# A two-layer encoder kernel: query factors, lambdas and copies of turned rows in another order

### What does this kernel compute?

```python
h = rms_norm(x, attn_norm_g[layer])
c_q, c_kv, k_rope, dq, dk, dv = jnp.split(h @ w_in[layer], splits, axis=-1)
o_a = mla_attention(c_q, c_kv, k_rope, positions, ...)   # low-rank q and kv, shared rotary key
o_b = diff_attention(dq, dk, dv, positions, ...)         # two softmax maps a head
g_a, g_b = jnp.split(jax.nn.sigmoid(h @ w_gate[layer]), 2, axis=-1)
merged = g_a * (o_a @ w_branch_a[layer]) + g_b * (o_b @ w_branch_b[layer])
x = x + merged @ w_out[layer]
h = rms_norm(x, ffn_norm_g[layer])
x = x + (swiglu(...) if layer % 2 == 0 else moe_swiglu(...))

# in diff_attention: rows of q and k are normalized in groups of 64 before the scores
q = rms_norm(q.reshape(b, s, DIFF_HEADS, 2, DIFF_HEAD_DIM), qn_g)
k = rms_norm(k.reshape(b, s, DIFF_HEADS, 2, DIFF_HEAD_DIM), kn_g)
lam = exp(sum(lam_q1 * lam_k1)) - exp(sum(lam_q2 * lam_k2)) + lambda_init
sc = einsum(q, k) * scale - slopes * abs(pq - pos)
w = p[:, :, 0] - lam * p[:, :, 1]
```

### What was edited?

On ScalarE the roots of `dq0` move ahead of the copy of the turned rotary key and the split of piece 9. On VectorE the scaling of `dq0` moves ahead of the lower split of piece 8, and in layer 0 the lambdas and distances move from behind the scaling of `dk0` to a place ahead of its group sums. On ScalarE the copy of the first head's turned probabilities moves ahead of the roots of `qn1` and the exponentials of the second head, and the copies of the first turned merged rows move ahead of the split of piece 39. On VectorE the first two low parts of the turned differential rows move ahead of the first gated merge.

```diff
@@ ScalarE, attention
                 squares(l, "dq0")
+                roots_of(l, "dq0")
                 o = of(l, "KR")
                 A(krT[:], o[:, 0:T], ACT.Copy).then_inc(operand, 1)
                 gave(l, "KR")
                 hi(at + 9)
-                roots_of(l, "dq0")
                 turned_op(l, "dq0", dqT, "dq")
...
                     hi(at + 16 + u)
+                    if u == 1:
+                        turned_prob(u - 1)
                     for v, name in ((1, "qn1"), (3, "dq1"), (7, "dk1")):
                         if u == v:
                             roots_of(l, name)
...
                     exps(u)
-                    if u != HEADS:
+                    if u not in (1, HEADS):
                         turned_prob(u - 1)
...
-                for n in range(36, 40):
+                for n in range(36, 39):
                     hi(at + n)
                 turned_merged(0)
                 turned_merged(1)
+                hi(at + 39)
@@ VectorE, attention
                 group_sums(l, "dq0")
+                scale(l, "dq0")
                 lo(at + 8)
-                scale(l, "dq0")
+                if l == 0:
+                    lambdas()
+                    distances()
                 group_sums(l, "dk0")
                 lo(at + 9)
                 scale(l, "dk0")
-                if l == 0:
-                    lambdas()
-                    distances()
...
                 dve.wait_ge(gate_ready, l + 1)
-                merge_a(0)
                 low_ob(0)
                 low_ob(1)
+                merge_a(0)
                 lo(at + 34)
```

### Where does the old version spend its time?

One profiled execution on the slowest core, in us unless ns is written; L12 is line 12 of the kernel. 1 busy time (PEld: TensorE's weight loads), 2 busy tenths in 40 slices (PEclk: granted clock), 3 DMA queues, 4 the chain that ended last, 5 costly groups with the idle time before them and its releaser, 6 DMA issues.

```text
span 1754.1 us, 23555 instructions
## 1 busy us (share of the span) xinstructions
PE 1724.1 (98%) x8170; PEld 1424.1 (81%) x8170; DVE 1385.7 (79%) x1365; ACT 1172.7 (67%) x1235; POOL 64.6 (4%) x85
## 2 busy tenths in 40 slices
PE   7899999999999999999999999999999999999998
PEld 6678888888887888888888888888888888888886
DVE  6766877554576768778988888898888888888996
ACT  7555774534466657648777777777777777777773
POOL 1120000000012000000000000000000000000000
PEclk9999999999999999999999999999999999999999
DMA  7433445555454343589999999999999999999991
GB/s 289 144 126 115 145 144 175 185 192 192 164 194 152 121 144 111 173 341 350 376 377 389 372 365 388 378 386 362 381 386 379 369 387 391 369 368 388 384 386 50
DMA packets 70599, 486.27 MB, mean 277 GB/s; under 512 B 8192, under 2 KB 8960, under 8 KB 13440
## 3 DMA queue, kind: packets, MB, share of 16 engines
q1 hardware_dynamic: 67216, 475.36, 72.1%
q0 software_dynamic: 2624, 9.44, 1.4%
q10 hardware_dynamic: 688, 0.55, 0.1%
HBM read 479.55 MB, written 5.77 MB: 277 GB/s over the span
## 4 chain that ended last, share of the span: by engine, by line
PE 93%; DVE 3%; ACT 2%; issue 1%; ACTq 1%; DMA 0%; DVEq 0%
PE ps_proj L1011 12%; PE ps_proj L1015 12%; PE ps_proj L1014 12%; PE ps_proj L575 8%; PE ps_proj L577 7%; PE ps_proj L578 7%; PE ps_score L1011 6%; PE ps_score L1015 6%; PE ps_score L1014 6%; PE ps_trans L606 2%; PE ps_score L569 2%; PE ps_ctx L569 2%; PE ps_score L575 2%; PE ps_score L578 2%; PE ps_score L577 2%; PE ps_trans L1047 1%
## 5 line engine op out<-in xcount | busy, mean ns | idle before, releaser
L2317 DVE TENSOR_TENSOR w_raw_r<-w_raw,hi 128x2048 fp32r<-128x2048 f32 x333 | 751.4, 2290 | 100.2 <-ACT hi L1552 86.3
L1552 ACT ACTIVATE hi<-w_raw 128x2048 fp32r<-128x2048 f32 x332 | 632.7, 1919 | 164.7 <-PE ps_score L1011 61.3
L1011 PE MATMUL ps_proj<-hi,he_hi 128*128 128x512 f32 x896 | 355.8, 397 | 0.0
L1015 PE MATMUL ps_proj<-w_raw_r,he_hi 128*128 128x512 f32 x896 | 349.7, 390 | 0.0
L1014 PE MATMUL ps_proj<-hi,he_lo 128*128 128x512 f32 x896 | 349.1, 390 | 0.0
L1674 DVE TENSOR_TENSOR raw_r<-raw,hi 128x2048 fp32r<-128x2048 f32 (+1 forms) x114 | 257.9, 2272 | 34.2 <-ACT hi L1159 28.0
L1159 ACT ACTIVATE hi<-raw 128x2048 fp32r<-128x2048 f32 (+1 forms) x114 | 215.4, 1893 | 102.0 <-PE ps_proj L577 55.9
L575 PE MATMUL ps_proj<-hi,hT_hi 128*128 128x512 f32 (+2 forms) x496 | 198.4, 400 | 2.0 <-DVEq L1660 2.0
L1015 PEld LDWEIGHTS ps_proj<-w_raw_r,he_hi 128*128 128x128 f32 x896 | 168.2, 188 | 36.3
L1011 PEld LDWEIGHTS ps_proj<-hi,he_hi 128*128 128x128 f32 x896 | 168.3, 188 | 34.3 <-issue 1.5
L1014 PEld LDWEIGHTS ps_proj<-hi,he_lo 128*128 128x128 f32 x896 | 168.5, 188 | 33.0
(11 more groups left out here) (388 smaller groups left out, 1993.5 us busy)
## 6 DMA issues: line engine op xcount, KB each, us to landing
w_raw<-in_w_exp SPq DMA_DIRECT2D x336, 1024.0 KB, 7.0
raw<-in_w_pre SPq DMA_DIRECT2D x110, 1024.0 KB, 4.9
y_rows<-y_sent POOLq DMA_DIRECT2D x7, 512.0 KB, 9.0
raw<-in_w_pre SPq DMA_DIRECT2D x4, 640.0 KB, 5.9
raw<-in_w_pre SPq DMA_DIRECT2D x2, 512.0 KB, 5.4
h_rows<-htok SPq DMA_DIRECT2D x1, 1024.0 KB, 4.9
out_rows<-x_tok SPq DMA_DIRECT2D x4, 256.0 KB, 2.7
x_tok<-in_x_rows ACTq DMA_DIRECT2D x2, 256.0 KB, 5.8
```

Of the source, the lines that this page charges most:

```text
L1011: m = nc.tensor.matmul(o, a_hi, w_h, start=first, stop=False)
L1015: return nc.tensor.matmul(o, a_hi, w_l, start=False, stop=last)
L1552: A(w_hi[k % HS][:], w_raw[n], ACT.Copy).then_inc(gran_hi, 1)
L2317: V.tensor_tensor(w_low[k % WS], w_raw[k % WS], w_hi[k % HS][:].bitcast(F32), ALU.subtract)\
```

### What were the times without the change?

| | |
|---|---|
| time, median of 3 | 1757.61 us |
| span of the profiled execution | 1754.1 us |
| TensorE matmul, busy | 1724.1 us (98%) |
| VectorE, busy | 1385.7 us (79%) |
| ScalarE, busy | 1172.7 us (67%) |
| mean granted clock of TensorE | 0.995 |
| stretch 0 to 255 us (attention of layer 0): TensorE busy, clock | 239.22 us, 0.99 |
| stretch 530 to 755 us (most of layer 1's attention): TensorE busy, clock | 220.46 us, 0.99 |
| stretch 1200 to 1400 us (experts): TensorE busy, DMA share | 200.00 us, 0.98 |

### What was predicted before the run?

The prediction took TensorE as the bound and summed 7.2 + 3.4 + 2.0 + 1.4 + 1.6 = 15.6 us of gain, less about 2 us for new waits, to forecast 1744 us, range 1741 to 1750.

### What happened to the run time?

The kernel now needs 0.96% less time.

The changed kernel takes 1740.16 us (median of four runs, 1739.74 to 1741.65) against 1757.8 us before (1757.19 to 1760.04). The ratio is 0.9904, with a 95% interval of 0.9892 to 0.9915.

The account below looks back on a forecast made before the run.

Parts of the forecast that it names:

- The bound: Whole kernel: TensorE bounds it, so only its own idle time and its slow stretches can be won.
- Whose order: First query chunk: ScalarE causes TensorE's 3.6 us wait, its roots standing behind the key copy and a weight split.
- The wait and the slow stretch of the first chunk: Scaled first query chunk, both layers: waits of 7.2 us in all and slow stretches of 3.4 us go.
- Lambdas and distances: Layer 0, VectorE's chain behind the key chunk: the 2.0 us bank wait goes, with 1.4 us of slow clock.
- The earlier copies: Turned probabilities and merged rows: two TensorE waits of 0.8 us each go, 1.6 us in the sum.
- a term put at nothing: Reordered gating, with the first gated merge later: adds nothing that the prediction counts.
- the discount: About 2 us taken off for waits appearing once TensorE comes earlier; lower value-weight splits have only about 1 us to spare.
- The other side: Three places per layer: ScalarE's waiting delays weight splits, TensorE loses 22 us, giving 1764 us; chance of slower 0.03.

### Why was the prediction right in its direction and off in its time?

The main cause of the gain is that ScalarE's reciprocal roots for the first query chunk no longer stand behind the copy of the turned rotary key and a 1.92 us weight split. TensorE lost its wait of 3.62 us for the scaled chunk in each of the two layers, and the slow stretch behind it. The same instructions of TensorE come 5.43 us earlier in layer 0 (3.78 + 1.65) and 5.24 us in layer 1 (3.88 + 1.36), 10.7 of the 16.0 us that the change is worth in the traces. (Such a step is how far the starts of the same TensorE instruction in the two traces move apart from one place to the next.) With the roots and the scaling of this chunk moved and nothing else, the kernel took 1748.64 us against 1756.82; with the roots alone, 1749.15 in one run.

- **The bound.** The prediction took TensorE as the bound and counted only its idle and slow time. That holds: its instructions are the same, and between the turned rotary key of layer 0 and the merged rows of layer 1 every step in the difference lies at one of its waits or behind one.
- **Whose order.** The prediction named ScalarE's order. With only the roots moved on ScalarE, TensorE's wait in layer 0 fell from 3.62 to 0.17 us; with only the scaling moved on VectorE it stayed at 3.62. In the kernel before, the sums that the roots need were ready at 47.90 us, but ScalarE stood waiting for the turned key until 50.06 and then did a weight split, as the rows below this list show. The Trainium skill, page "TensorE: Matmul & The Clock Gate", section "Architectural detail: the array is 16× 32×32, not 1× 128×128", calls the queues of ScalarE and VectorE strictly first in, first out; the trace agrees with it here.
- **The wait and the slow stretch of the first chunk.** The prediction had 7.2 us for the two waits and 3.4 us for the two slow stretches, 10.6 us; the steps are 7.7 and 3.0, 10.7. That the sum came out so close is in part luck, as the two errors cancel. From start to start the turn of the chunk lost 3.78 us in layer 0, where the idle time was 3.62. The slow stretch of layer 1 cost less than that of layer 0, which the prediction took twice: there the granted clock was at 0.50 already 0.6 us before TensorE had anything to do. The granted clock behind the wait in layer 0 was 0.51 for 3.45 us, and is 1.00 there now. The Trainium skill, page "TensorE: Matmul & The Clock Gate", section "What's actually happening", has two clock levels, the lower one as the default and the higher one released by activity; the two levels in these rows agree.
- **Lambdas and distances.** In layer 0 TensorE waited at the first product of the differential values for a PSUM bank that VectorE had to free. Moving the lambdas and distances out of the way was forecast to give 2.0 us for this wait and 1.4 us for the slow clock behind it. Measured 2.06 and 1.56. With the query chunk alone moved, the wait stayed (2.4 us); with the query chunk put back and all the other moves kept, it was gone. The other moves come later in the kernel than this wait, so it is the lambdas' move that removes it.
- **The earlier copies.** Forecast 1.6 us; the steps at the probabilities and the two merged products sum to 2.1 us (0.91 + 0.60 + 0.59).
- **The steps that failed: a term put at nothing, and the discount.** The prediction said that the reordered gating, where the first merge comes later, adds nothing that it counts. It gave 0.9 us (0.34 + 0.56): TensorE's wait of 0.2 us in each layer for a bank in the middle of the turned differential rows is gone, and the eight turns run in one go. That wait is there with the query chunk alone moved, and gone with the chunk put back and the other moves kept. The prediction also took off about 2 us for waits that would appear once TensorE came earlier, and looked for them at the lower splits for the value weights. No wait appeared there in the changed kernel. The new ones stand at the turn of the rotated queries, where TensorE now waits for GpSimd, and cost 0.67 and 0.65 us, 1.3 in all. So these two terms together are -0.4 us and not -2.
- **What the sum would have given.** The terms that the prediction added up, 15.6 us, measured 16.4 (10.7 + 3.6 + 2.1); with the 0.9 and the -1.3 that makes the 15.97 in the traces. Without the discount the forecast would have been 1742 us, inside the range but still 1.8 us above the measured median.
- **The rest of the miss, and the range.** The medians differ by 17.6 us, the spans of the two profiled executions by 14.3. The changed kernel's profiled execution took 1741.65 us, 1.5 above its median. That of the kernel before has a span of 1754.1 us; another run of this kernel with a span of 1754.2 took 1756.11, so an estimate for it is 1756 us, 1.8 below the median. So this part of the difference is the spread of executions of one kernel: the kernel before took 1755.41 to 1760.04 us in its twelve runs here. The lower end of the range, 1741, left no room for that spread. Whether any of it belongs to the change isn't settled.
- **The other side.** The prediction's way to a slower kernel, 1764 us, needed ScalarE to hold back weight splits while it stands waiting for turned rows. The split behind the turned merged rows did come later, but TensorE has no wait for a split in the changed kernel.

ScalarE in the kernel before, layer 0, around the first query chunk:

```profile
50.06 0.38 ACT L1350 ACTIVATE krT<-ps_trans 128x256 f32<-128x256 f32 x1 [4.49 <-PE ps_trans L606]
50.62 1.92 ACT L1159 ACTIVATE hi<-raw 128x2048 fp32r<-128x2048 f32 x1 [0.18 <-issue]
52.62 0.49 ACT L1177 ACTIVATE ry<-ss,epsx 128x8 f32<-128x8 f32 x2
53.18 0.22 ACT L1179 ACTIVATE ry<-ry 128x16 f32<-128x16 f32 x1
```

Windows of the kernel before in layer 1: the last 0.6 us of the wait, and the 4.1 us behind it. The columns are the stretch, its length, the busy time and count of TensorE's matmuls and weight loads, VectorE, ScalarE and GpSimd, the granted clock, the DMA share and GB/s.

```profile
534.30:534.89 0.59, 0.00 (x1) 0.01 (x1) 0.41 (x1) 0.00 (x0) 0.00 (x0) 0.50 0.00 0
534.89:538.99 4.10, 4.10 (x17) 3.67 (x18) 0.00 (x0) 2.62 (x3) 0.00 (x0) 0.66 0.01 2
```

The new wait can be seen in the timeline of GpSimd in the changed kernel, layer 0. Its last sum ends at 87.64 (86.36 + 1.28), and TensorE starts the turn at 87.70. The first of its four steps takes 2.74 us where the next one of the same form takes 0.74.

```profile
81.53 2.74 POOL L2490 TENSOR_TENSOR rspare<-rop,tabs 128x256 f32<-128x256 f32 x1 [3.18 <-DVEq L1758]
84.23 0.74 POOL L2491 TENSOR_TENSOR rspare<-rop,tabs 128x256 f32<-128x256 f32 x1
84.93 1.29 POOL L2493 TENSOR_TENSOR zb<-rop,tabs 128x512 f32<-128x512 f32 x1
86.36 1.28 POOL L2495 TENSOR_TENSOR zb<-zb,rspare 128x512 f32<-128x512 f32 x1
```

The kernel before shows how little there was to spare here: the same last sum ended at 94.28 (92.99 + 1.29), 0.95 us before TensorE's turn.

```profile
92.99 1.29 POOL L2492 TENSOR_TENSOR zb<-zb,rspare 128x512 f32<-128x512 f32 x1
```

```profile
95.23 1.03 PE L606 MATMUL ps_trans<-cst,zb 128*128 128x128 f32 x8
```

Counted from the turn of the rotary key, TensorE came to this place 9.1 us earlier (95.00 - 86.76 + 0.85 for the product in front of the turn), GpSimd's last sum only 7.5 (94.28 - 87.64 + 0.85). The 1.6 us between them used up the 0.95 and left 0.65, which is what the turn lost (0.67).

### What carries over to other kernels?

Where engines work in order, put a short step that another engine waits for (here 0.8 us of roots, 48.78 to 49.56 us in the changed kernel) ahead of long work that isn't due yet, and ahead of a wait for the very engine that it feeds. Work that nobody waits for yet, such as lambdas and distances, belongs where its engine is idle anyway, ahead of the next arrival and not behind it. A removed wait of a bound engine is worth more than its length when the profile shows a low clock behind it; but subtract new waits only where a row shows which step has little to spare, as GpSimd's last sum does here with 0.95 us.

### What did the runs show of the hardware?

The slow stretch doesn't follow a wait every time. Behind the same wait of 3.6 us for the scaled chunk of layer 1, the granted clock over the next 4.10 us was 0.66 in the kernel before, 0.58 with only VectorE's scaling moved, and 1.00 with the lambdas and copies moved but the query chunk put back. A shorter wait was followed by one as well: behind the 2.4 us for a freed bank, with both moves of the query chunk and nothing else, the granted clock was 0.61 over the next 4.26 us.

The routing stage of layer 1, whose code is the same in all these kernels, differs by up to 3.0 us between executions. The stretch from the first product with merged rows to the first turned row of the second expert took 144.60 us in the kernel before, 144.75 in the changed one, and 147.56 with both moves of the query chunk alone. Windows of that last kernel in this stage, columns as in the windows above: a stretch with turns that the kernel does only to keep TensorE busy, and the 6 us behind it.

```profile
773.73:778.03 4.30, 4.30 (x22) 4.24 (x23) 2.80 (x17) 3.00 (x7) 1.00 (x5) 0.50 1.01 421
778.03:784.00 5.97, 4.97 (x32) 4.91 (x31) 3.19 (x5) 1.54 (x2) 0.00 (x0) 0.59 0.55 226
```

The same two places in the changed kernel:

```profile
767.29:771.18 3.89, 3.89 (x23) 3.88 (x22) 2.99 (x19) 3.13 (x6) 0.96 (x5) 0.56 1.03 428
...
771.18:777.00 5.82, 4.83 (x43) 4.58 (x40) 4.42 (x10) 2.67 (x5) 0.00 (x0) 1.00 0.73 300
```

The clock behind these turns was 0.59 in one and 1.00 in the other. So here a gain of a few microseconds is better read from the starts of the same instructions than from two medians.

GpSimd rotates the queries of a layer in two passes; the timeline above is the second pass in layer 0. Its first product took 2.74 us where the next one of the same form took 0.74. It started at 81.53 us, while VectorE's lower split ran from 81.39 to 83.68 (2.29 us), and ended at 84.27, 0.6 us behind it. In the first pass, the third step (128x512) took 3.35 us beside such a split where it took 1.29 in the second pass, and the split, which started at 72.90 while GpSimd's second product ran (72.86 to 73.60), took 2.85 us. The Trainium skill, page "SBUF — State Buffer", section "SBUF: two separate sides", describes an exclusive lock on ports that GpSimd shares with VectorE, also for a VectorE operation with two inputs from SBUF; these times agree with that, but no run here took the split away to show it.
